# Running sums for the attention tails, and ScalarE weighing both copies of x, in a one-layer hybrid decoder step

## The chip, the cores and the metric

The kernel runs on one core of a Trainium2 chip. The metric is the device time of one execution in microseconds (us), the median of several. The engines are called as the profile calls them: PE is TensorE (matrix products; PEld its weight loads), DVE is VectorE, ACT is ScalarE, POOL is GpSimd, SP is SyncE. Each engine runs its own queue of instructions in order, and the engines wait for each other by semaphores.

## The reference, cut to what matters

One inference step of a decoder layer for 512 prompt tokens and 8 sample tokens: a half-step SwiGLU network, a mixing layer with three branches (a Mamba-2 state-space branch "SSD", a short convolution, stick-breaking attention), and another SwiGLU network. The change touches two of the branches.

Stick-breaking attention, for each head (8 heads of 64) and each block of 128 queries, over all key blocks up to its own:

```python
log_beta = jax.nn.log_sigmoid(z)
log_keep = jnp.where(mask, jax.nn.log_sigmoid(-z), 0.0)
log_tail = lax.cumsum(log_keep, axis=3, reverse=True) - log_keep
weights = jnp.exp(jnp.where(mask, log_beta + log_tail, -jnp.inf))
```

The tail of key j is the sum of the softplus of z over all later keys: those of j's own block that come after it, and all keys of every later block.

SSD, in chunks of 128 tokens, uses two weighted copies of the convolved x, one with weight `dt` (for the output inside the chunk) and one with weight `dt * to_end` (for the chunk's state):

```python
xd = xh * dt[..., None]
y_diag = jnp.einsum("bclsg,bclsge,bcsgep->bclgep", cb, decay, xd)
chunk_states = jnp.einsum("bclgn,bclge,bclgep->bcgepn", bc, to_end, xd)
```

## The kernel before

Everything is laid out with features on the 128 partitions and the 520 tokens along the free axis. All dense products are split in three: a weight unit of 1024 x 128 arrives by DMA (SP's queue) in `stage`, ACT rounds it to `w_hi` (`round_unit`, line 436), DVE makes the rest `w_lo` (`rest_unit`, line 441), and PE multiplies hi by hi, hi by lo and lo by hi (`multiply_unit`, line 462: 48 matmuls of 260 columns for a unit). Two units' weights are kept at a time, four in `stage`.

**Attention** is a loop over four tiles of two heads each. In a tile PE runs eight units, `unit(0)` to `unit(7)`, and between them the attention's own small products. The scores of head e lie in 1280 columns: key block 0 with 512 queries at column 0, block 1 with 384 at 512, block 3 with 128 at 896, block 2 with 256 at 1024. Part n = 0 is columns 896 to 1280, part n = 1 is 0 to 896. For each head, ACT takes three functions of the scores (`softplus_log`), DVE makes the masked softplus `spl` (`softplus`), ACT rounds it to `spl_hi` (`softplus_high`, line 751), DVE makes `spl_lo` (`softplus_low`, line 1112). PE then makes the tails in `tails(e)`: for each key block a product with the triangle `after_r` (line 1758), and for each pair of a block and a later block a product with `ones_r` (line 1764), each once for hi and once for lo. DVE subtracts the tails (`take_tail`, line 1121), ACT exponentiates (`weights`), DVE masks (`mask_weights`), and PE's `values` multiplies with v. PE's order is unit(5), tails(0), unit(6), tails(1), unit(7), values. The order on DVE and ACT is written out by hand, with the weight units' `round_unit` and `rest_unit` between the steps.

**SSD** is a loop over eight tiles. For tile t+1, PE turns x into PSUM (`turn`); DVE makes `xd` (`tile_xd`, line 1321, one instruction of 512 columns); ACT waits for it and makes `xde` (`weigh_states`, line 858, eight instructions of 64 columns). DVE also runs the state recurrence (`hin`, line 1347), multiplies decays (`csb`, `gbuf`, lines 1356 and 1359), and rests the weight units; PE runs 12 row blocks of dense units per tile (a unit has eight), the state products (line 1924) and the y products (lines 1940 and 1944), which wait for `gbuf`.

Of the kernel before, what the change touches and what calls it, by code (L numbers as in the profile page):

```python
# [14 lines left out]
F32 = mybir.dt.float32  # L15
# [5 lines left out]
ds = bass.ds  # L21
# [105 lines left out]
def build(nc, ins, outs):  # L127
    ctx = ExitStack()
    with ctx:
# [42 lines left out]
        def plan(at, *tenants):  # L172
# [29 lines left out]
        qr, kr, vr, qh, kh, v_tok, zb, lg, spl, strict, spl_hi, spl_lo, _ = plan(  # L202
# [3 lines left out]
            ("spl_hi", [P, 2, SCORES], F32R), ("spl_lo", [P, 2, SCORES], F32R))  # L206
# [100 lines left out]
        def signal(name, n):  # L307
            signals.append(Signal(sem(name), n))
            return signals[-1]
# [12 lines left out]
        sp_made = signal("sp_made", 4)  # L322
        sp_hi_ready = signal("sp_hi_ready", 4)
        sp_ready = signal("sp_ready", 4)
# [332 lines left out]
        def _(act):  # L657
# [72 lines left out]
            with act.Fori(0, SB_T) as t:  # L730
# [17 lines left out]
                def softplus_high(e, n):  # L748
                    part = SCORE_PARTS[n]
                    act.wait_ge(sp_made.sem, sp_made.now(t, 2 * e + n))  # L750
                    nc.scalar.activation(spl_hi[:, e, part], spl[:, e, part], ACT.Copy).then_inc(sp_hi_ready.sem, 1)

# [19 lines left out]
                softplus_high(0, 1)  # L772
                softplus_log(1)
                weights(0)
                softplus_high(1, 0)
                softplus_high(1, 1)
                round_unit(U_ATT + 7, up, DT)
# [73 lines left out]
            def weigh_states(t):  # L851
                act.wait_ge(xd_ready.sem, xd_ready.now(0, t))
                act.wait_ge(dt_end_made, 1)
                act.wait_ge(states_ready.sem, states_ready.now(0, t - 1))
                for c in range(CH):
                    for e in range(2):
                        at = P * c + HD * e
                        last = nc.scalar.activation(xde[:, c, HD * e:HD * e + HD], ps[:, turned_bank(t), at:at + HD],
                                                    ACT.Copy, scale=dt_end[:, c, 2 * t + e:2 * t + e + 1])
                last.then_inc(xde_ready.sem, 1)  # L860

# [107 lines left out]
        def _(dve):  # L969
# [97 lines left out]
            with dve.Fori(0, SB_T) as t:  # L1067
                link.loop(t, 2 * 3 + 1)
# [40 lines left out]
                def softplus_low(e, n):  # L1109
                    part = SCORE_PARTS[n]  # L1110
                    dve.wait_ge(sp_hi_ready.sem, sp_hi_ready.now(t, 2 * e + n))
                    nc.vector.tensor_tensor(spl_lo[:, e, part], spl[:, e, part], spl_hi[:, e, part].bitcast(F32),
                                            ALU.subtract).then_inc(sp_ready.sem, 1)
# [36 lines left out]
                softplus_low(0, 1)  # L1150
                log_beta(0)
                take_rest(4, zs[:, ds(2 * t + 1, 1), :])
# [6 lines left out]
                softplus_low(1, 1)  # L1159
                mask_weights(0)  # L1160
                take_rest(5, xb[:, ds(3 * t, 1), 3:3 + T])
                rest_unit(U_ATT + 7, up, DT)
# [155 lines left out]
            def tile_xd(t):  # L1318
                dve.wait_ge(xs_turned.sem, xs_turned.now(0, t))
                turned = ps[:, turned_bank(t), :].rearrange("p (c h d) -> p c h d", c=CH, h=2)  # L1320
                nc.vector.tensor_tensor(xd[:, t % 2, :, :].rearrange("p c (h d) -> p c h d", h=2), turned,
                                        dt_tok[:, :, 2 * t:2 * t + 2].unsqueeze(3).broadcast_to([P, CH, 2, HD]),
                                        ALU.mult).then_inc(xd_ready.sem, 1)

            tile_xd(0)
# [89 lines left out]
            for t in range(SSD_T):  # L1415
# [15 lines left out]
                if t < SSD_T - 1:  # L1431
                    tile_xd(t + 1)
# [241 lines left out]
        def _(pe):  # L1674
# [48 lines left out]
            with pe.Fori(0, SB_T) as t:  # L1723
# [26 lines left out]
                def tails(e):  # L1750
                    if e:
                        pe.wait_ge(tail_taken.sem, tail_taken.now(t, 0))
                    for j in reversed(range(CH)):
                        if j in (3, 1):
                            pe.wait_ge(sp_ready.sem, sp_ready.now(t, 2 * e + (j == 1)))
                        at = SCORE_AT[j]
                        for n, part in enumerate((spl_hi, spl_lo)):
                            mm = nc.tensor.matmul(flat[:, 2048 + at:2048 + at + SCORE_W[j]], after_r[:, :],
                                                  part[:, e, at:at + SCORE_W[j]], start=n == 0,
                                                  stop=j == CH - 1 and n == 1)  # L1760
                        for later in range(j + 1, CH):
                            skip = P * (later - j)
                            for n, part in enumerate((spl_hi, spl_lo)):
                                mm = nc.tensor.matmul(flat[:, 2048 + at + skip:2048 + at + SCORE_W[j]], ones_r[:, :],
                                                      part[:, e, SCORE_AT[later]:SCORE_AT[later] + SCORE_W[later]],
                                                      start=False, stop=later == CH - 1 and n == 1)
                    mm.then_inc(tail_summed.sem, 1)
# [273 lines left out]
```

## Time and profile before

| | us |
|---|---|
| median of 3 runs (range) | 1434.86 (1432.54 to 1435.57) |
| time of the profiled execution | 1434.89 |
| span of the profiled execution | 1432.8 |
| PE busy | 1413.9 |
| DVE busy | 781.0 |
| ACT busy | 497.4 |
| the four attention tiles | 401 to 640 |
| the eight SSD tiles | 790 to 892 |

The span is the time from the first to the last instruction; some 2.1 us lie around it. PE is the engine that is nearly always busy, so the waits of PE and the pieces of the chain that are not PE's are what to look at. A start in the timeline is when an instruction begins on the engine; PE's matmuls overlap, so the distance between two starts says what one costs.

### The profile page before, as it was taken

To read this page: it belongs to the slowest core of one execution; us is meant where nothing else is said; L and a number is where in the kernel's file an instruction comes from. 1 tells how busy PE (TensorE), PEld (TensorE's weight loads), DVE (VectorE), ACT (ScalarE), POOL (GpSimd) and SP (SyncE) were. 2 spreads that over 40 slices of the span, in tenths; PEclk is the share of its full clock that TensorE was granted. 3 is DMA by queue.
4 is the path that set the end of the run, shared out by engine and by line. 5 is a ranking of instruction groups with operands and counts; after the bars stand their busy time and mean duration, and the time that the engine had idled before them with its cause. 6 is when DMAs were issued, how large, how long until landed. Compare 5 with 4: busy or idle time off the path is not lost.

```text
span 1432.8 us, 28577 instructions
## 1 busy us (share of the span) xinstructions
PE 1413.9 (99%) x11704; PEld 1386.5 (97%) x11704; DVE 781.0 (55%) x977; ACT 497.4 (35%) x714; POOL 174.5 (12%) x188
## 2 busy tenths in 40 slices
PE   8999999999999999999999999999999999999999
PEld 8999999999999999999998899999999999999999
DVE  5444444433347567475887899775555554443222
ACT  5223222221235435252232765643232222222111
POOL 1000000011100000007700110110146530000000
PEclk9999999999999999999999999999999999999999
DMA  6333333333332223329966765555358753323322
GB/s 180 91 99 89 88 88 92 90 107 117 104 99 80 77 59 88 95 71 304 314 192 192 205 173 153 173 173 181 89 160 210 217 154 94 88 86 94 95 84 83
DMA packets 271289, 187.29 MB, mean 131 GB/s; under 512 B 8080, under 2 KB 248176, under 8 KB 271104
## 3 DMA queue, kind: packets, MB, share of 16 engines
q1 hardware_dynamic: 258848, 151.56, 36.1%
q0 software_dynamic: 8928, 28.56, 7.3%
q10 hardware_dynamic: 3456, 6.39, 1.2%
q8 instruction: 38, 0.62, 0.2%
q14 instruction: 19, 0.16, 0.0%
HBM read 162.42 MB, written 17.77 MB: 126 GB/s over the span
## 4 chain that ended last, share of the span: by engine, by line
PE 81%; DVE 9%; ACT 3%; issue 3%; DMA 2%; SPq 2%; DVEq 0%; ACTq 0%
PE ps L462 75%; PE ps L1970 2%; DVE w_lo L441 2%; DMA stage<-in_w_in 1%; DVE spl L1105 1%; PE ps L1746 1%; DVE hin L1347 1%; DVE gbuf L1359 1%; DVE csb L1356 1%; SPq L560 1%; PE ps L1775 1%; SPq L562 1%; DMA gates_kept<-prod 1%; PE ps L1940 1%; PE ps L1734 0%
## 5 line engine op out<-in xcount | busy, mean ns | idle before, releaser
L462 PE MATMUL ps<-xg_hi,w_hi 128*128 128x260 f32 x2512 | 513.8, 286 | 4.0 <-issue 2.2
L462 PE MATMUL ps<-xg_hi,w_lo 128*128 128x260 f32 x2512 | 506.5, 283 | 0.0
L462 PE MATMUL ps<-xg_lo,w_hi 128*128 128x260 f32 x2512 | 505.6, 283 | 0.0
L441 DVE TENSOR_TENSOR w_lo<-stage,w_hi 128x1024 fp32r<-128x1024 f32 (+1 forms) x229 | 294.0, 1284 | 254.6 <-ACT w_hi L436 249.7
L462 PEld LDWEIGHTS ps<-xg_hi,w_hi 128*128 128x128 f32 x2512 | 388.0, 189 | 13.3 <-issue 9.2
L462 PEld LDWEIGHTS ps<-xg_hi,w_lo 128*128 128x128 f32 x2512 | 387.7, 189 | 0.0
L462 PEld LDWEIGHTS ps<-xg_lo,w_hi 128*128 128x128 f32 x2512 | 386.9, 188 | 0.0
L436 ACT ACTIVATE w_hi<-stage 128x1024 fp32r<-128x1024 f32 (+1 forms) x229 | 237.1, 1037 | 321.9 <-PE ps L462 246.2
L462 PE MATMUL ps<-hid_hi,w_hi 128*128 128x260 f32 x704 | 141.9, 283 | 0.0
L462 PE MATMUL ps<-hid_hi,w_lo 128*128 128x260 f32 x704 | 141.5, 282 | 0.0
L462 PE MATMUL ps<-hid_lo,w_hi 128*128 128x260 f32 x704 | 141.3, 282 | 0.0
L462 PEld LDWEIGHTS ps<-hid_lo,w_hi 128*128 128x128 f32 x704 | 108.6, 188 | 0.0
L462 PEld LDWEIGHTS ps<-hid_hi,w_hi 128*128 128x128 f32 x704 | 108.4, 188 | 0.0
L462 PEld LDWEIGHTS ps<-hid_hi,w_lo 128*128 128x128 f32 x704 | 108.3, 188 | 0.0
L698 ACT ACTIVATE hid_hi<-prod 128x520 f32 (+1 forms) x44 | 28.2, 640 | 181.9 <-DVE prod L1011 181.9
L696 ACT ACTIVATE silu<-silu 128x520 f32<-128x520 f32 x44 | 28.1, 639 | 168.3 <-DVE silu L990 168.3
L990 DVE TENSOR_TENSOR silu<-ps,rstd 128x520 f32<-128x520 f32 x44 | 30.8, 700 | 79.0 <-PE ps L462 74.6
L1011 DVE TENSOR_TENSOR prod<-ps,silu 128x520 f32<-128x520 f32 x44 | 30.8, 700 | 65.1 <-PE ps L462 65.0
L1014 DVE TENSOR_TENSOR hid_lo<-prod,hid_hi 128x520 f32 (+1 forms) x44 | 36.3, 826 | 40.6 <-ACT hid_hi L698 40.6
L1024 DVE SCALAR_TENSOR_TENSOR x<-ps,x 128x520 f32<-128x520 f32 x24 | 16.8, 700 | 53.7 <-PE ps L462 53.7
L1568 POOL TENSOR_TENSOR pages<-pages,qb 128x1024 f32<-128x1024 f32 x16 | 40.1, 2532 | 14.5 <-DMA pages<-in_cache_sb_k 14.5
L1531 POOL COPY sumsq<-sq 128x520 f32<-128x520 f32 x2 | 1.2, 620 | 310.2 <-ACT sq L666 310.2
(306 smaller groups left out, 1420.3 us busy)
## 6 DMA issues: line engine op xcount, KB each, us to landing
stage<-in_w_in SPq DMA_DIRECT2D x69, 512.0 KB, 5.3
stage<-in_ffn_w_gate SPq DMA_DIRECT2D x44, 512.0 KB, 3.8
stage<-in_ffn_w_up SPq DMA_DIRECT2D x44, 512.0 KB, 3.7
stage<-in_ffn_w_down SPq DMA_DIRECT2D x32, 448.0 KB, 3.6
stage<-in_ffn_w_down SPq DMA_DIRECT2D x16, 512.0 KB, 3.8
pages<-in_cache_sb_k SPq DMA_DIRECT2D x32, 256.0 KB, 4.7
pages<-in_cache_sb_v SPq DMA_DIRECT2D x32, 256.0 KB, 3.7
gates<-gates_kept POOLq DMA_DIRECT2D x24, 260.0 KB, 4.0
```

The source lines that it names most:

```text
L436: nc.scalar.activation(high(u0)[:, 0:kt, :], stage[:, s, 0:kt, :], ACT.Copy).then_inc(hi_ready, 1)
L441: nc.vector.tensor_tensor(low(u0)[:, 0:kt, :], stage[:, s, 0:kt, :], high(u0)[:, 0:kt, :].bitcast(F32), ALU.subtract).then_inc(unit_split, 1)
L462: mm = nc.tensor.matmul(out[:, h, :], wt[:, k, :], v[:, h * HALF:(h + 1) * HALF], start=start and k == 0 and n == 0, stop=stop and k == kt ...
L560: page = sp.value_load(table[0:1, ds(i * (SLOTS * PAGES) + b * PAGES + p, 1)], min_val=0, max_val=cache.shape[1] - 1)
L696: nc.scalar.activation(silu[:, :], silu[:, :], ACT.Silu).then_inc(silu_ready, 1)
L698: nc.scalar.activation(hid_hi[:, ds(h, 1), :], prod[:, :].unsqueeze(1), ACT.Copy).then_inc(hid_hi_ready, 1)
L990: return nc.vector.tensor_tensor(dst, acc(o), halves(rstd[:, :]), ALU.mult)
L1011: nc.vector.tensor_tensor(halves(prod[:, :]), acc(o), halves(silu[:, :]), ALU.mult).then_inc(acc_read, 1)
L1014: nc.vector.tensor_tensor(hid_lo[:, ds(h, 1), :], prod[:, :].unsqueeze(1), hid_hi[:, ds(h, 1), :].bitcast(F32), ALU.subtract).then_inc(hid ...
L1024: nc.vector.scalar_tensor_tensor(halves(x[:, c, :]), acc(o), factor, halves(x[:, c, :]), ALU.mult, ALU.add).then_inc(acc_read, 1)
L1568: last = nc.gpsimd.tensor_tensor(half, half, query.unsqueeze(1).broadcast_to(pair), ALU.mult)
L1970: mm = nc.tensor.matmul(acc(o + n)[:, h, :], wt[:, r, 4 * n + k, :], v[:, 8 + 4 * n + k, h * HALF:(h + 1) * HALF], start=k == 0 and m == 0 ...
```

## The change

It has two parts.

1. In attention, DVE adds the softplus sums of the later key blocks in place (`run_sums`: first 128 columns, then 256 that use the result), ACT rounds them to `run_hi` (`run_high`, two instructions), DVE makes `run_lo` (`run_low`, two instructions). `tails` first makes the four pairs of triangle products, then waits once for the running sums, then multiplies ones with five blocks of 128, 128, 128, 128 and 256 columns, instead of six of 128, 256, 128, 384, 256 and 128, each hi and lo. On DVE `run_low(0)` stands behind `log_beta(0)`; for the second head, `rest_unit(U_ATT + 7)` stands between `run_sums(1)` and `run_low(1)`, and `mask_weights(0)` moves behind it. On ACT `run_high(0)` stands ahead of `softplus_log(1)`, and `run_high(1)` ahead of `round_unit(U_ATT + 7)`.
2. In SSD, for tiles 1 to 7, DVE's `tile_xd` is gone. ACT's `weigh_states` makes `xde` as before, and then `xd` by eight more instructions of 64 columns. Tile 0 stays on DVE.

The diff, without the hunks that only allocate `run_hi` and `run_lo` and change the count of DVE's chained steps in the loop from 7 to 9 (eight leading spaces taken off each line):

```diff
@@ -319,9 +320,9 @@
 z_biased = signal("z_biased", 4)
 log_ready = signal("log_ready", 4)
 sums_rounded = sem("sums_rounded")
-sp_made = signal("sp_made", 4)
-sp_hi_ready = signal("sp_hi_ready", 4)
-sp_ready = signal("sp_ready", 4)
+sp_made = signal("sp_made", 6)
+sp_hi_ready = signal("sp_hi_ready", 6)
+sp_ready = signal("sp_ready", 6)
 tail_summed = signal("tail_summed", 2)
 tail_taken = signal("tail_taken", 2)
 w_exped = signal("w_exped", 2)
@@ -747,8 +748,17 @@

         def softplus_high(e, n):
             part = SCORE_PARTS[n]
-            act.wait_ge(sp_made.sem, sp_made.now(t, 2 * e + n))
+            act.wait_ge(sp_made.sem, sp_made.now(t, 3 * e + n))
             nc.scalar.activation(spl_hi[:, e, part], spl[:, e, part], ACT.Copy).then_inc(sp_hi_ready.sem, 1)
+
+        def run_high(e):
+            act.wait_ge(sp_made.sem, sp_made.now(t, 3 * e + 2))
+            if e:
+                act.wait_ge(tail_summed.sem, tail_summed.now(t, 0))
+            else:
+                act.wait_ge(tail_summed.sem, tail_summed.before(t, 1))
+            nc.scalar.activation(run_hi[:, 0:256], spl[:, e, 640:896], ACT.Copy)
+            nc.scalar.activation(run_hi[:, 256:384], spl[:, e, 1152:1280], ACT.Copy).then_inc(sp_hi_ready.sem, 1)

         def weights(e):
             act.wait_ge(tail_taken.sem, tail_taken.now(t, e))
@@ -770,10 +780,12 @@
         softplus_high(0, 0)
         round_unit(U_ATT + 6, up, DT)
         softplus_high(0, 1)
+        run_high(0)
         softplus_log(1)
         weights(0)
         softplus_high(1, 0)
         softplus_high(1, 1)
+        run_high(1)
         round_unit(U_ATT + 7, up, DT)
         round_unit(U_ATT + 8, up, DT)
         weights(1)
@@ -849,8 +861,10 @@
                              ).then_inc(decay_ready.sem, 1)

     def weigh_states(t):
-        act.wait_ge(xd_ready.sem, xd_ready.now(0, t))
+        act.wait_ge(xs_turned.sem, xs_turned.now(0, t))
+        act.wait_ge(xd_ready.sem, xd_ready.now(0, t - 1))
         act.wait_ge(dt_end_made, 1)
+        act.wait_ge(y_summed.sem, y_summed.now(0, t - 2))
         act.wait_ge(states_ready.sem, states_ready.now(0, t - 1))
         for c in range(CH):
             for e in range(2):
@@ -858,6 +872,13 @@
                 last = nc.scalar.activation(xde[:, c, HD * e:HD * e + HD], ps[:, turned_bank(t), at:at + HD],
                                             ACT.Copy, scale=dt_end[:, c, 2 * t + e:2 * t + e + 1])
         last.then_inc(xde_ready.sem, 1)
+        for c in range(CH):
+            for e in range(2):
+                at = P * c + HD * e
+                last = nc.scalar.activation(xd[:, t % 2, c, HD * e:HD * e + HD],
+                                            ps[:, turned_bank(t), at:at + HD], ACT.Copy,
+                                            scale=dt_tok[:, c, 2 * t + e:2 * t + e + 1])
+        last.then_inc(xd_ready.sem, 1)

     def copy_state(t):
         act.wait_ge(states_ready.sem, states_ready.now(0, t))
@@ -1108,8 +1129,21 @@

         def softplus_low(e, n):
             part = SCORE_PARTS[n]
-            dve.wait_ge(sp_hi_ready.sem, sp_hi_ready.now(t, 2 * e + n))
+            dve.wait_ge(sp_hi_ready.sem, sp_hi_ready.now(t, 3 * e + n))
             nc.vector.tensor_tensor(spl_lo[:, e, part], spl[:, e, part], spl_hi[:, e, part].bitcast(F32),
+                                    ALU.subtract).then_inc(sp_ready.sem, 1)
+
+        def run_sums(e):
+            dve.wait_ge(sp_ready.sem, sp_ready.now(t, 3 * e + 1))
+            link(nc.vector.tensor_tensor(spl[:, e, 1152:1280], spl[:, e, 1152:1280], spl[:, e, 896:1024], ALU.add))
+            nc.vector.tensor_tensor(spl[:, e, 640:896], spl[:, e, 640:896], spl[:, e, 1024:1280], ALU.add
+                                    ).then_inc(sp_made.sem, 1)
+
+        def run_low(e):
+            dve.wait_ge(sp_hi_ready.sem, sp_hi_ready.now(t, 3 * e + 2))
+            nc.vector.tensor_tensor(run_lo[:, 0:256], spl[:, e, 640:896], run_hi[:, 0:256].bitcast(F32),
+                                    ALU.subtract)
+            nc.vector.tensor_tensor(run_lo[:, 256:384], spl[:, e, 1152:1280], run_hi[:, 256:384].bitcast(F32),
                                     ALU.subtract).then_inc(sp_ready.sem, 1)

         def log_beta(e):
@@ -1148,7 +1182,9 @@
         softplus_low(0, 0)
         rest_unit(U_ATT + 6, up, DT)
         softplus_low(0, 1)
+        run_sums(0)
         log_beta(0)
+        run_low(0)
         take_rest(4, zs[:, ds(2 * t + 1, 1), :])
         dve.wait_ge(v_turned.sem, v_turned.now(t))
         nc.vector.tensor_copy(v_tok[:, :, :], ps[:, 7, :].rearrange("p (c d) -> p c d", c=CH)
@@ -1157,9 +1193,11 @@
         softplus(1)
         softplus_low(1, 0)
         softplus_low(1, 1)
+        run_sums(1)
+        rest_unit(U_ATT + 7, up, DT)
+        run_low(1)
+        take_rest(5, xb[:, ds(3 * t, 1), 3:3 + T])
         mask_weights(0)
-        take_rest(5, xb[:, ds(3 * t, 1), 3:3 + T])
-        rest_unit(U_ATT + 7, up, DT)
         log_beta(1)
         take_rest(6, xb[:, ds(3 * t + 1, 1), 3:3 + T])
         take_tail(1)
@@ -1315,14 +1353,11 @@
     dve.wait_ge(dt_end_made, 1)
     dve.wait_ge(xs_ready.sem, xs_ready.now(NS // SLOTS - 1, SLOTS - 1))

-    def tile_xd(t):
-        dve.wait_ge(xs_turned.sem, xs_turned.now(0, t))
-        turned = ps[:, turned_bank(t), :].rearrange("p (c h d) -> p c h d", c=CH, h=2)
-        nc.vector.tensor_tensor(xd[:, t % 2, :, :].rearrange("p c (h d) -> p c h d", h=2), turned,
-                                dt_tok[:, :, 2 * t:2 * t + 2].unsqueeze(3).broadcast_to([P, CH, 2, HD]),
-                                ALU.mult).then_inc(xd_ready.sem, 1)
-
-    tile_xd(0)
+    dve.wait_ge(xs_turned.sem, xs_turned.now(0, 0))
+    nc.vector.tensor_tensor(xd[:, 0, :, :].rearrange("p c (h d) -> p c h d", h=2),
+                            ps[:, turned_bank(0), :].rearrange("p (c h d) -> p c h d", c=CH, h=2),
+                            dt_tok[:, :, 0:2].unsqueeze(3).broadcast_to([P, CH, 2, HD]),
+                            ALU.mult).then_inc(xd_ready.sem, 1)
     nc.vector.tensor_tensor(xde[:, :, :].rearrange("p c (h d) -> p c h d", h=2),
                             ps[:, turned_bank(0), :].rearrange("p (c h d) -> p c h d", c=CH, h=2),
                             dt_end[:, :, 0:2].unsqueeze(3).broadcast_to([P, CH, 2, HD]),
@@ -1428,8 +1463,6 @@
                                   ).then_inc(yc_sampled, 1)
             nc.vector.memset(scx[:, 0:2], 0.0)
         tile_states(t)
-        if t < SSD_T - 1:
-            tile_xd(t + 1)
         if t % 2:
             sc_unit(it, 1)
             rest_unit(u + 3, 0, DT)
@@ -1752,18 +1785,20 @@
                 pe.wait_ge(tail_taken.sem, tail_taken.now(t, 0))
             for j in reversed(range(CH)):
                 if j in (3, 1):
-                    pe.wait_ge(sp_ready.sem, sp_ready.now(t, 2 * e + (j == 1)))
+                    pe.wait_ge(sp_ready.sem, sp_ready.now(t, 3 * e + (j == 1)))
                 at = SCORE_AT[j]
                 for n, part in enumerate((spl_hi, spl_lo)):
                     mm = nc.tensor.matmul(flat[:, 2048 + at:2048 + at + SCORE_W[j]], after_r[:, :],
                                           part[:, e, at:at + SCORE_W[j]], start=n == 0,
                                           stop=j == CH - 1 and n == 1)
-                for later in range(j + 1, CH):
-                    skip = P * (later - j)
-                    for n, part in enumerate((spl_hi, spl_lo)):
-                        mm = nc.tensor.matmul(flat[:, 2048 + at + skip:2048 + at + SCORE_W[j]], ones_r[:, :],
-                                              part[:, e, SCORE_AT[later]:SCORE_AT[later] + SCORE_W[later]],
-                                              start=False, stop=later == CH - 1 and n == 1)
+            pe.wait_ge(sp_ready.sem, sp_ready.now(t, 3 * e + 2))
+            for at, width, own, sums in ((1024 + P, P, 896, None), (512 + P, P, 1024, None),
+                                         (512 + 2 * P, P, None, 256), (P, P, 512, None), (2 * P, 2 * P, None, 0)):
+                for part, run in ((spl_hi, run_hi), (spl_lo, run_lo)):
+                    moving = part[:, e, own:own + width] if sums is None else run[:, sums:sums + width]
+                    mm = nc.tensor.matmul(flat[:, 2048 + at:2048 + at + width], ones_r[:, :], moving,
+                                          start=False,
+                                          stop=part is spl_lo and at not in (512 + P, P))
             mm.then_inc(tail_summed.sem, 1)

         def values():
```

## Rows read from the trace of the kernel before

**Rows 1.** The page: PE's busy time, and the chain that ended last by engine.
```profile
PE 1413.9 (99%) x11704; PEld 1386.5 (97%) x11704; DVE 781.0 (55%) x977; ACT 497.4 (35%) x714; POOL 174.5 (12%) x188
...
PE 81%; DVE 9%; ACT 3%; issue 3%; DMA 2%; SPq 2%; DVEq 0%; ACTq 0%
```

**Rows 2.** Windows: stretch, its length, busy time (x instructions) by engine, PEclk, DMA share, GB/s.
```profile
400.90:460.90 60.00, 59.90 (x472) 56.17 (x470) 36.59 (x50) 28.15 (x35) 0.00 (x0) 1.00 0.31 89
...
790.00:920.00 130.00, 121.96 (x1124) 118.04 (x1124) 114.18 (x193) 88.54 (x207) 15.15 (x25) 1.00 0.64 176
```

**Rows 3.** Waits of PE, 800 to 893 us: total, times, longest.
```profile
PE ps L1940 <- DVE gbuf L1359: 6.3, 8, 1.8
```

**Rows 4.** Timeline of PE in the first attention tile: start us, us, engine, line.
```profile
441.36 0.22 PE L1764 MATMUL ps<-spl_hi,ones_r 128*128 128x128 f32 x1
...
441.53 0.39 PE L1758 MATMUL ps<-spl_hi,after_r 128*128 128x384 f32 x1
...
442.86 0.33 PE L1764 MATMUL ps<-spl_hi,ones_r 128*128 128x384 f32 x1
...
443.20 0.28 PE L1764 MATMUL ps<-spl_hi,ones_r 128*128 128x256 f32 x1
...
443.74 0.50 PE L462 MATMUL ps<-xg_hi,w_hi 128*128 128x260 f32 x2
...
452.57 0.39 PE L462 MATMUL ps<-xg_hi,w_hi 128*128 128x260 f32 x1
```

**Rows 5.** Timeline of DVE in the first attention tile.
```profile
438.32 0.42 DVE L1099 TENSOR_TENSOR spl<-spl,strict 128x256 f32<-128x256 f32 x1
...
440.27 1.08 DVE L1112 TENSOR_TENSOR spl_lo<-spl,spl_hi 128x896 fp32r<-128x896 f32 x1
441.27 1.48 DVE L1116 SCALAR_TENSOR_TENSOR zb<-zb,lg 128x1280 f32<-128x1280 f32 x1
...
444.12 1.48 DVE L1121 TENSOR_TENSOR zb<-zb,ps 128x1280 f32<-128x1280 f32 x1
...
447.56 0.42 DVE L1099 TENSOR_TENSOR spl<-spl,strict 128x256 f32<-128x256 f32 x1
...
449.01 1.09 DVE L1112 TENSOR_TENSOR spl_lo<-spl,spl_hi 128x896 fp32r<-128x896 f32 x1 [0.55 <-ACT spl_hi L751]
...
451.30 1.22 DVE L441 TENSOR_TENSOR w_lo<-stage,w_hi 128x1024 fp32r<-128x1024 f32 x1
...
457.61 0.76 DVE L1099 TENSOR_TENSOR zb<-zb,strict 128x256 f32<-128x256 f32 x2 [0.21 <-ACT zb L755]
```

**Rows 6.** Timeline of ACT in the first attention tile.
```profile
439.64 0.51 ACT L743 ACTIVATE lg<-zb 128x384 f32<-128x384 f32 x1
...
443.23 1.05 ACT L745 ACTIVATE lg<-lg,one 128x896 f32<-128x896 f32 x1
...
448.02 0.96 ACT L751 ACTIVATE spl_hi<-spl 128x896 fp32r<-128x896 f32 x1 [0.70 <-DVE spl L1099]
448.88 2.00 ACT L436 ACTIVATE w_hi<-stage 128x1024 fp32r<-128x1024 f32 x2
```

**Rows 7.** Groups of DVE and of ACT, 790 to 897 us: busy us, mean ns.
```profile
L1321 DVE TENSOR_TENSOR xd<-ps,dt_tok 128x512 f32<-128x512 f32 x8 | 5.5, 685 | 0.0
...
L858 ACT ACTIVATE xde<-ps,dt_end 128x64 f32<-128x64 f32 x56 | 12.1, 321 | 0.0
```

**Rows 8.** Timeline of PE: the y matmuls of SSD tiles 0, 1, 6 and 7 begin.
```profile
801.56 0.44 PE L1940 MATMUL ps<-gbuf,xd 128*64 128x128 f32 x4 [1.76 <-DVE gbuf L1359]
...
814.67 0.44 PE L1940 MATMUL ps<-gbuf,xd 128*64 128x128 f32 x4 [0.99 <-DVE gbuf L1359]
...
877.97 0.44 PE L1940 MATMUL ps<-gbuf,xd 128*64 128x128 f32 x4 [0.24 <-DVE gbuf L1359]
...
890.48 0.44 PE L1940 MATMUL ps<-gbuf,xd 128*64 128x128 f32 x4 [0.84 <-DVE gbuf L1359]
```

**Rows 9.** Windows (columns as in rows 2): the stretch with the lowest clock.
```profile
730.00:734.00 4.00, 4.00 (x23) 4.00 (x23) 1.59 (x5) 3.54 (x5) 2.18 (x4) 0.57 0.28 99
```

More of the change, by code:

```diff
@@ L200, in build @@
             ("la_t", [SSD_HEADS, T], F32))
-        qr, kr, vr, qh, kh, v_tok, zb, lg, spl, strict, spl_hi, spl_lo, _ = plan(
+        qr, kr, vr, qh, kh, v_tok, zb, lg, spl, strict, spl_hi, spl_lo, run_hi, run_lo, _ = plan(
             end_branch, ("qr", [P, T], F32), ("kr", [P, T], F32), ("vr", [P, T], F32), ("qh", [P, T], F32),
@@ L205, in build @@
             ("lg", [P, 2, SCORES], F32), ("spl", [P, 2, SCORES], F32), ("strict", [P, P], F32),
-            ("spl_hi", [P, 2, SCORES], F32R), ("spl_lo", [P, 2, SCORES], F32R))
+            ("spl_hi", [P, 2, SCORES], F32R), ("spl_lo", [P, 2, SCORES], F32R),
+            ("run_hi", [P, 3 * P], F32R), ("run_lo", [P, 3 * P], F32R))
         pages, q_row, qb, zd, lgd, spd, end_sample = plan(
@@ L1067, in _ @@
             with dve.Fori(0, SB_T) as t:
-                link.loop(t, 2 * 3 + 1)
+                link.loop(t, 2 * 3 + 3)
                 up = 8 * t
```

## Prediction

> **What bounds the kernel now.** I read the page first, for which engine is full: PE is busy for 1413.9 of 1432.8 us, and 81% of the chain that ended last is PE's [rows 1]. So columns taken off PE count in full only if nothing new makes it wait, and every new wait of PE counts in full. Then I read windows of the two stages that the change touches. In an attention tile PE is busy 59.90 of 60.00 us with DVE at 36.59 and ACT at 28.15; in SSD PE is busy 121.96 of 130.00 and DVE 114.18 [rows 2]. The waits of PE say what is missing in SSD: 6.3 us in all, eight waits, each on DVE's `gbuf` [rows 3]. Last I read the timelines, because DVE and ACT are only 61% and 47% busy in attention and yet stand in a long dependent chain (softplus, rounding, rest, tails) that runs just ahead of PE. The reader should see in them that the chain has no slack to give: unit 7 starts at 452.57 [rows 4], and its weights are rested from 451.30 for 1.22 us, until 452.52 [rows 5].
>
> **Attention, what goes.** A pair of ones products (hi and lo) costs 0.17 us at 128 columns (441.36 to 441.53) and 0.34 at 384 (442.86 to 443.20) [rows 4]; between them, about 0.235 at 256. Six pairs cost 3 x 0.17 + 2 x 0.235 + 0.34 = 1.32 us; five pairs (four of 128, one of 256) cost 0.92. That saves 0.4 us per head, 8 x 0.4 = 3.2 us in all.
>
> **Attention, what comes: the first head.** Prices: DVE takes 0.42 us at 256 columns and 1.08 at 896 [rows 5], so 0.29 at 128 by that line. ACT takes 0.51 at 384 and 0.96 at 896 [rows 6], so 0.40 at 256 and 0.29 at 128. Instructions that don't depend on each other overlap by 0.1, and a hand-over costs 0.04 to 0.15. Now along the queue of the first tile:
> - DVE's last rest `spl_lo` runs from 440.27 to 441.35 [rows 5]. `run_sums(0)`: 0.29 + 0.42 and two hand-overs, to 442.15.
> - ACT's `run_high(0)`: 0.40 + 0.29 less the overlap, to 442.8. Meanwhile DVE has begun `log_beta(0)` (1.48 us), which ends at 443.55; `run_low(0)` is queued behind it and ends at 444.25.
> - PE has made the triangle products by 442.4 (they wait until 441.35 for the same rest, then 0.4 for the 384 columns [rows 4] and by the same slope 0.53 for the 512), and waits some 2.0 us, to 444.35. Ones: 0.92, and unit 6 starts at 445.3, not at 443.74 [rows 4]: 1.55 us late.
>
> What queues behind: on ACT, `softplus_log(1)` starts at about 442.7 instead of 439.64 and ends at 447.3 instead of 444.28 [rows 6]. DVE needs its last result at 447.8, so this delay is just hidden. On DVE, `take_tail(0)` now waits for PE until 445.45 instead of 444.12, and the second head's last mask ends at 449.3 instead of 447.98 [rows 5].
>
> **The second head.** ACT's rounding of 896 columns moves from 448.02 [rows 6] to 449.35, DVE's rest from 449.01 [rows 5] to 450.35, ending 451.45. `run_sums(1)` ends at 452.2, `run_high(1)` at 452.85. Here the order costs most: `run_low(1)` stands behind `rest_unit` 7, which waits for ACT's `round_unit` 7, and that now stands behind `run_high(1)` (before, it began at 448.88 [rows 6], hidden under PE's unit 6). So rounding (1.0, the two at 448.88 take 2.00) to 453.8, rest (1.22) to 455.05, `run_low(1)` to 455.6. PE, ready for the ones at 452.45, waits 3.2 us, to 455.7, and unit 7 starts at 456.65 instead of 452.57: 4.1 us late. DVE then has take, mask, `log_beta`, take, `take_tail`, and after ACT the last mask. Before, from the end of unit 7's rest (452.52) to the end of that mask (457.61 + 0.76 [rows 5]) took 5.85; one take and one mask come to stand in it, 0.6 + 0.7, so it ends at 462.7. PE ends unit 7 at 462.6. The tile is 4.2 to 4.4 us longer, take 4.3. PE has no slack in which to win this back, so 4 x 4.3 = **+17.2 us**, the saved columns already counted. Bounds: if each PE wait is 0.3 us less or more than worked out, 14.8 to 19.6.
>
> **SSD.** DVE loses seven instructions of 685 ns [rows 7], 0.60 each in a full queue. ACT gains 7 x 8 of 321 ns, overlapped 1.6 us per tile, and is idle for 130.00 - 88.54 = 41.5 us of the stage, 5.2 per tile [rows 2]; `xde` is still made first, so the state products aren't later. If that cover were gone, 7 x 1.6 = 11 us would be at stake. The gain is bounded by PE's wait in each tile: 1.76 in tile 0, 0.99 in odd ones (tile 1 shown), 0.24 in even ones (tile 6) [rows 8]. Tiles 0, 1, 3, 5 give 0.60 each, tiles 2, 4, 6 only 0.24, then PE itself is the limit: **-3.1 us**. Tile 7 has no `tile_xd` already and shows the shortened period: 890.48 - 877.97 = 12.51 us, where 814.67 - 801.56 = 13.11 with it [rows 8]. Bounds: 2.4 (the odd tiles and tile 0) and 4.2 (all seven in full).
>
> The row says that one DVE instruction (0.69 us) does what ACT does in eight (1.7 us). The Trainium skill ("ScalarE: Activation LUTs", Rules for kernel authors) says to use VectorE, not ScalarE, for a multiply. By that rule the move would be a loss of engine time of 1.0 us per tile, 7 us if ACT were the bound; the row agrees on the price, and only ACT's idle time makes it a gain here.
>
> **The sum.** 1434.89 + 17.2 - 3.1 = 1449.0. The profiled execution (1434.89) stands at the median (1434.86), so nothing is to be shifted.
>
> **The rivals.**
> - *The clock falls in the new waits* (20%). The stretch 730 to 734 ran at a mean clock of 0.57, so it spent most of it at 1.2 instead of 2.4 GHz, which lost 4 x 0.43 = 1.7 us, with PE not idle at all [rows 9]. Against it: the SSD stage, with waits up to 1.8 us, has 1.00 [rows 2, 3]; but 3.2 us is longer than any of them. Once per tile: 4 x 1.7, 1455.8 us; twice, 1462.6. The Trainium skill ("TensorE: Matmul & The Clock Gate", Why this matters for your kernels) warns that idle gaps between bursts of matmuls bring the lower clock back; no wait of this trace is long enough to show it.
> - *The second head's queue order costs nothing* (13%): `round_unit` 7 and `rest_unit` 7 are quick enough to lie beside the rest. Then `run_low(1)` ends at 453.5, unit 7 starts at 454.6, 2.0 us late: 1434.9 + 8 - 3.1 = 1439.8 us. Against it stands the order of both queues.
> - *Faster: the running sums are there before PE needs them* (5%). At PE's one wait for them in `tails` nothing is late, and only the saved columns and SSD's gain are left: 1434.9 - 3.2 - 3.1 = 1428.6 us. It decides if the two waits of a tile together stay under 1.6 us (0.8 of saved columns and 0.8 of SSD's gain per tile); I work out 5.2. In its favour: DVE idles for 40% of a tile. Against: it idles between the steps of this chain, not beside it.
> - *ACT becomes SSD's bound* (7%): its 1.6 us push the next unit's rounding or `conv_tap`, and SSD's gain is gone: 1452 us. For it: ACT's queue is fixed, and its idle time need not lie where the new work comes. Against it: three times as much idle time as new work.
>
> **How the numbers follow.** The sum as worked out holds 55%, with its own range 1445 to 1453 (from the bounds above). The range 1440 to 1457 leaves out the faster case and the upper part of the clock's. This kernel's measurement can tell about 0.2% from no change, 2.9 us. Faster: the third rival, 5%. Same: PE's waits by chance of the size that cancels the gains, 2%. Slower: the rest, 93%.
>
> **What would show it.** In the profile after: PE waits on DVE's `run_low` at the first ones product in `tails`, eight times, alternately about 2.0 and 3.2 us; attention tiles of about 64 us; `softplus_log(1)` some 3 us later on ACT; tiles in SSD alternately 12.5 and 12.1 us apart, with PE's wait for `gbuf` nearly gone in even ones; 56 new ACT instructions of 0.32 us. I am wrong if PE's waits before the ones products are under 1 us, or if DVE or ACT catch up between tiles and the tile's length doesn't grow.

## The result: 18 us slower, as forecast in direction; the tiles' waits hit, the clock came on top

The changed kernel takes 1452.92 us (median of 4 runs, 1451.32 to 1456.14), the kernel before 1435.21 on the same chip (1432.54 to 1435.84). The ratio is 1.0133 with a 95% interval of 1.012 to 1.0145. The forecast was 1449.0, range 1440 to 1457. The medians differ by 17.7 us; the ratio stands for 19.1. The profiled execution, 1454.32 us, lies 1.4 us above the median, so sums read from its trace come out larger: its span is 19.5 us longer than that of the kernel before.

The page of the changed kernel: PE's busy time grew by 7 us, the span by 19.5, so most of the loss is waiting (compare [rows 1]). The busy time holds matmuls that ran at the lower clock.

```profile
PE 1421.3 (98%) x11688; PEld 1392.5 (96%) x11688; DVE 787.5 (54%) x1002; ACT 513.1 (35%) x786; POOL 175.0 (12%) x188
```

The waits of PE from 400 us on (total, times, longest). The first row is new, the second answers to [rows 3], 6.3 us before:

```profile
PE ps L1799 <- DVE run_lo L1146: 16.3, 8, 3.1
PE ps L1975 <- DVE gbuf L1394: 3.4, 5, 1.2
```

PE's timeline in the first attention tile (it answers to [rows 4]). The last triangle product, then the first ones product after its wait, in the first and in the second head:

```profile
442.57 0.40 PE L1791 MATMUL ps<-spl_lo,after_r 128*128 128x512 f32 x1
444.83 0.33 PE L1799 MATMUL ps<-spl_hi,ones_r 128*128 128x128 f32 x1 [1.86 <-DVE run_lo L1146]
...
446.68 0.64 PE L463 MATMUL ps<-xg_hi,w_hi 128*128 128x260 f32 x2
...
454.41 0.40 PE L1791 MATMUL ps<-spl_lo,after_r 128*128 128x512 f32 x1
457.14 0.33 PE L1799 MATMUL ps<-spl_hi,ones_r 128*128 128x128 f32 x1 [2.33 <-DVE run_lo L1146]
...
458.37 0.40 PE L463 MATMUL ps<-xg_hi,w_hi 128*128 128x260 f32 x2
```

DVE and ACT at the second head, in two timelines. They answer to [rows 5] and [rows 6]: the rest of unit 7 waits 1.63 us for ACT, and `run_low(1)` is queued behind it.

```profile
453.26 0.42 DVE L1139 TENSOR_TENSOR spl<-spl 128x256 f32<-128x256 f32 x1
455.32 1.23 DVE L442 TENSOR_TENSOR w_lo<-stage,w_hi 128x1024 fp32r<-128x1024 f32 x1 [1.63 <-ACT w_hi L437]
456.46 0.42 DVE L1144 TENSOR_TENSOR run_lo<-spl,run_hi 128x256 fp32r<-128x256 f32 x1
456.80 0.28 DVE L1146 TENSOR_TENSOR run_lo<-spl,run_hi 128x128 fp32r<-128x128 f32 x1
```

```profile
453.72 0.42 ACT L760 ACTIVATE run_hi<-spl 128x256 fp32r<-128x256 f32 x1 [1.94 <-DVE spl L1139]
454.05 0.29 ACT L761 ACTIVATE run_hi<-spl 128x128 fp32r<-128x128 f32 x1
454.25 1.99 ACT L437 ACTIVATE w_hi<-stage 128x1024 fp32r<-128x1024 f32 x2
```

Windows of the changed kernel (columns as in [rows 2]). After each wait of the first tile the clock fell to 1.2 GHz for 3.2 us:

```profile
445.30:448.50 3.20, 3.20 (x17) 3.20 (x17) 2.27 (x4) 2.48 (x4) 0.00 (x0) 0.51 0.04 10
...
459.10:462.30 3.20, 3.20 (x17) 3.20 (x16) 2.94 (x4) 0.15 (x1) 0.00 (x0) 0.50 0.23 69
```

The end of a tile is best read from the copy of its output on DVE. Its starts in the changed kernel:

```profile
468.29 0.69 DVE L1208 COPY yc<-ps 128x512 f32 x1 [1.62 <-PE ps L1810]
...
534.07 0.69 DVE L1208 COPY yc<-ps 128x512 f32 x1 [1.62 <-PE ps L1810]
...
598.46 0.69 DVE L1208 COPY yc<-ps 128x512 f32 x1 [1.73 <-PE ps L1810]
...
664.34 0.69 DVE L1208 COPY yc<-ps 128x512 f32 x1 [1.62 <-PE ps L1810]
```

Before, these copies start at 461.09, 520.81, 580.54 and 640.26: tiles of 59.72 us. Now the tiles are 66.4 (7.2 later, less 0.5 by which this execution entered the stage later), 65.8, 64.4 and 65.9: 23.6 us more in attention. By windows of 2 us, 10.2 us of full-speed time were lost there to six stretches at the lower clock.

How much of the 23.6 us is the clock's can be read at the end of a tile, where `values` needs both DVE's last mask and the end of PE's unit 7. In the second tile before the change and in the third after it:

```profile
517.32 0.76 DVE L1099 TENSOR_TENSOR zb<-zb,strict 128x256 f32<-128x256 f32 x2 [0.21 <-ACT zb L755]
518.25 2.37 PE L1775 MATMUL ps<-zb,v_tok 128*64 128x512 f32 x16
```

```profile
595.02 0.76 DVE L1120 TENSOR_TENSOR zb<-zb,strict 128x256 f32<-128x256 f32 x2 [0.21 <-ACT zb L765]
595.93 2.37 PE L1810 MATMUL ps<-zb,v_tok 128*64 128x512 f32 x16
```

In both, `values` starts about 0.16 us after the mask's end (518.08 and 595.78). Before, PE's unit 7 ended at the same moment; in the changed kernel's third tile only DVE's mask was waited for. From a tile's start, the copy of the tile before, DVE's chain takes 56.99 us to the end of the last mask before (461.09 to 518.08) and 61.71 after (534.07 to 595.78), 4.7 us more. The third tile, 64.39 us, is that chain and nothing more, though it holds one stretch at the lower clock: that one came ahead of PE's second wait, which only became shorter (1.72 us). In the other three tiles a stretch falls on unit 7, and `values` starts 1.5 us after the mask. So the queues cost **4 x (64.39 - 59.72) = 18.7 us** and the clock the other **4.9 us** of this execution.

SSD gave back what was forecast. The y products of tile 0 begin 22.2 us later than before, those of tile 7 only 19.6 us (910.12 against 890.48 in [rows 8]), and 0.6 us had been gained ahead of tile 0's (its wait is 1.17 instead of 1.76): 3.2 us. In sum: 0.5 + 23.6 in attention, -1.3 in the gate stage between, -3.2 in SSD: 19.6, and 19.5 is what the span shows. The low-clock stretch of [rows 9], which lost 1.7 us, isn't there in this execution; that this is the whole of the 1.3 isn't shown.

### The profile page after: what moved, and what is told of

Same layout as the page of the kernel before. It is cut to its first block, busy times and chain, and to the rows that moved or that the text cites. A ratio compares the mean times of both kernels' runs of the same rounds, so it can differ in the third digit from the quotient of the medians.

```text
span 1452.3 us, 28721 instructions
## 1 busy us (share of the span) xinstructions
PE 1421.3 (98%) x11688; PEld 1392.5 (96%) x11688; DVE 787.5 (54%) x1002; ACT 513.1 (35%) x786; POOL 175.0 (12%) x188
## 4 chain that ended last, share of the span: by engine, by line
PE 83%; DVE 7%; ACT 4%; issue 3%; SPq 1%; DMA 1%; DVEq 0%; ACTq 0%; POOL 0%; POOLq 0%
PE ps L463 75%; PE ps L2005 2%; DVE w_lo L442 1%; PE ps L1799 1%; DMA stage<-in_w_in 1%; DVE spl L1126 1%; ACT w_hi L437 1%; DVE spl_lo L1133 1%; SPq L561 1%; PE ps L1779 1%; PE ps L1810 1%; DVE zd L1255 1%; SPq L563 1%; PE ps L1767 0%; PE ps L1975 0%
```

## The experiments

Each kernel ran against the kernel before on the same chip; that one's median was 1433.3 to 1434.0 us. Differences in microseconds are of medians; the changed kernel is put at 1452.4 us beside them, its ratio of 1.0133 times 1433.33 (with its difference of medians, 17.7 us, it would be 1451.0). "Tile" is the distance of two such copies, 59.72 us before.

### Each part alone

`ssd_only` is the kernel before with part 2, `att_only` the changed kernel with part 2 undone:

```diff
             def weigh_states(t):
-                act.wait_ge(xd_ready.sem, xd_ready.now(0, t))
+                act.wait_ge(xs_turned.sem, xs_turned.now(0, t))
...
-                if t < SSD_T - 1:
-                    tile_xd(t + 1)
```

> Only the SSD part of the change. If DVE's queue was the limit in tiles 0, 1, 3, 5 and PE in 2, 4, 6: 3.1 us less than the kernel before (about 1432), with tile distances alternately 12.5 and 12.1 us. If ACT became the bound or DVE's removed instructions were covered: no change within 1 us.

> Only the attention part. If the two parts are independent: the changed kernel's time plus 3.1 us, about 1456, that is 21 us over the kernel before. If the SSD part pays back something that attention delayed, less than that.

`ssd_only` took 1430.32 us, a ratio of 0.9978 (0.9969 to 0.9987): 3.0 us less. `att_only` took 1456.71, 1.016 (1.0144 to 1.0175): 23.4 us more; expected 21. The parts add up (20.4 against 19.1 or 17.7) within the intervals. The y products in `ssd_only`, PE's timeline (tiles 0, 1, 3 and 7; in the even ones between, PE no longer waits):

```profile
803.27 0.44 PE L1947 MATMUL ps<-gbuf,xd 128*64 128x128 f32 x4 [1.17 <-DVE gbuf L1368]
...
815.77 0.44 PE L1947 MATMUL ps<-gbuf,xd 128*64 128x128 f32 x4 [0.39 <-DVE gbuf L1368]
...
840.35 0.44 PE L1947 MATMUL ps<-gbuf,xd 128*64 128x128 f32 x4 [0.42 <-DVE gbuf L1368]
...
889.53 0.44 PE L1947 MATMUL ps<-gbuf,xd 128*64 128x128 f32 x4 [0.83 <-DVE gbuf L1368]
```

Tile 0's wait went from 1.76 to 1.17 and tile 1's from 0.99 to 0.39 [rows 8]: 0.6 each, one `tile_xd` in a full queue. 815.77 - 803.27 is 12.50 us, the distance that tile 7 had already. The 0.39 belongs to an execution in which the state products of tile 0 came late and left ACT ahead (DVE waited 3.86 us for them). In the changed kernel and in `ssd_rest_first` below, which have the same SSD part, that wait was 2.10, and tile 1 waits 0.58 and 0.56, so there it gains 0.4.

### How much room ACT has in SSD

`ssd_twice` adds eight narrow ACT instructions to each `weigh_states`, ahead of `xd`, into a spare tile:

```diff
+                        nc.scalar.activation(spare[:, 2 * c + e, :], ps[:, turned_bank(t), at:at + 8], ACT.Copy,
+                                             scale=dt_tok[:, c, 2 * t + e:2 * t + e + 1])
```

> The SSD part alone, with eight more ACT instructions (8 columns wide, into a spare tile) ahead of xd in each weigh_states. ACT was idle 5.2 us per tile on the mean, but in places only 1.9 us. If the mean counts: the same 1430 as with the SSD part alone. If the shortest gap counts (tile 0, ahead of copy_state): 1 to 2 us of the 3 us gain are lost.

1431.82 us, ratio 0.9987 (0.9978 to 0.9996): a gain of 2.2 us by medians and 1.9 by the ratio, where `ssd_only` had 3.0. The two intervals overlap, so the times alone don't show the loss. The timeline does. Only tile 1 waits longer; the last row is DVE's state recurrence (`hin`) ahead of it:

```profile
814.23 0.44 PE L1953 MATMUL ps<-gbuf,xd 128*64 128x128 f32 x4 [1.53 <-DVE gbuf L1374]
...
838.79 0.44 PE L1953 MATMUL ps<-gbuf,xd 128*64 128x128 f32 x4 [0.39 <-DVE gbuf L1374]
```

```profile
808.18 1.49 DVE L1362 SCALAR_TENSOR_TENSOR hin<-hin,ch_dec,ps 128x64 f32<-128x64 f32 x6 [2.16 <-ACT hin L880]
```

1.53 against the 0.56 of `ssd_rest_first`, whose tile 0 began alike, is 1.0 us, the whole difference. It comes by way of ACT's `copy_state`, which is queued behind `weigh_states`: DVE waits 2.16 us for it, 1.19 in `ssd_rest_first`, 1.21 in the changed kernel and 1.02 before. So what counts is the shortest gap in ACT's queue (tile 0, 1.85 us before), as the second theory has it, not the mean. There the change already takes the whole gap and 0.2 us more.

### The saved columns by themselves

`columns_only` is the kernel before with five pairs of ones products that read `spl_hi` and `spl_lo`. It makes no running sums, and its tails leave out the sums over more than one later block.

```diff
-                        for later in range(j + 1, CH):
...
+                    for at, width, own in ((1024 + P, P, 896), (512 + P, P, 1024), (512 + 2 * P, P, 1152),
+                                           (P, P, 512), (2 * P, 2 * P, 640)):
```

> The kernel before with the ones products cut to five blocks per head that read the rounded softplus itself: no running sums are made and the tails leave out the sums over more than one later block. So only PE's columns are saved: 1024 per head, 3.2 us in all, if PE is the bound at that place. If the chain of DVE and ACT is the bound there (unit 7 waits for its weights' rest, which waits behind it): less than half of it, within 1.5 us of the kernel before.

1433.65 us, ratio 1.0 (0.9991 to 1.0009); tiles of 59.70. Nothing of the 3.2 us arrives. Two things eat it. The products themselves save less than I worked out: narrow ones in a row start every 0.11 us (0.06 and 0.11 by turns was what I had read in [rows 4]), so the five pairs take 1.23 us in the changed kernel (457.14 to 458.37, above), not 0.92. That leaves about 0.1 us a head of the 0.4, which the times couldn't show in any case. And PE wasn't the bound there, which the rows show: unit 6 waits until DVE has emptied its bank (`take_rest(4)`), and `values` waits for the last mask. The bank is empty at 444.14, and unit 6 follows:

```profile
443.44 0.70 DVE L990 TENSOR_TENSOR zs<-ps,rstd 128x520 f32 x1
```

```profile
444.27 0.50 PE L462 MATMUL ps<-xg_hi,w_hi 128*128 128x260 f32 x2
```

From the first triangle product to unit 6 it is 2.84 us in the kernel before (440.90 to 443.74) and 2.83 here (441.44 to 444.27), though the last narrow product starts 0.17 us sooner (2.43 against 2.60).

### The sums made, but not used

`sums_unused` is `att_only` with PE's products as before the change: DVE and ACT make the running sums in the same places, and PE waits for none of them.

```diff
-                    pe.wait_ge(sp_ready.sem, sp_ready.now(t, 3 * e + 2))
-                    for at, width, own, sums in (...):
+                        for later in range(j + 1, CH):
```

> The changed kernel's attention on DVE and ACT (running sums, their rounding and low part are made, in the same places), with PE's products as before the change, so that PE waits for none of it; SSD as before the change. If PE's wait for the sums is the whole cause: close to the kernel before (within 2 us). If the work on the queues of DVE and ACT costs by itself, since it delays take_tail, softplus_log of the second head, and the rounding and rest of unit 7: unit 7 then still starts 2 to 3 us late in each tile, 8 to 12 us in all, without PE waiting for a sum.

1455.6 us, 1.0157 (1.0142 to 1.0173): 21.6 us more than before, against 23.4 for `att_only`. Without its wait for a sum PE waits almost as long for something else. Its waits, 400 to 670 us:

```profile
PE ps L463 <- DVE xb L1002: 10.2, 4, 2.6
PE ps L463 <- DVE zs L1002: 5.0, 4, 1.3
```

These are `take_rest(5)` and `take_rest(4)`, which empty the banks that units 7 and 6 write. On DVE they stand behind `run_low`. The tiles are 64.9 us long, three of them with a stretch at the lower clock. DVE's chain, from copy to last mask, takes 61.34 us (530.84 to 592.18), nearly the 61.71 of the changed kernel:

```profile
591.42 0.76 DVE L1111 TENSOR_TENSOR zb<-zb,strict 128x256 f32<-128x256 f32 x2 [0.21 <-ACT zb L765]
```

So of the 4.7 us by which the chain grew, 4.35 are there without PE's new wait; the wait is mostly where the loss shows. It is made by what the queues of DVE and ACT hold up. The second theory was right in kind, but its 8 to 12 us were half of what came: in the second tile unit 7 starts 3.8 us late and not 2 to 3, the last mask ends 4.35 us late, and where the clock fell it added 0.8.

### The order on ACT

`round_first` is the changed kernel with one line moved:

```diff
                 softplus_high(1, 1)
-                run_high(1)
                 round_unit(U_ATT + 7, up, DT)
+                run_high(1)
```

> The changed kernel with ACT's rounding of unit 7's weights ahead of its rounding of the second head's running sums. If the second head's longer wait comes from the queue order (rounding and rest of unit 7 between the sums and their low part): the last low part ends 1.7 us earlier in each tile, 7 us in all, and about 1446. If the order is free because the chain of the sums itself is the limit: no change within 1 us.

1442.66 us, 1.0064 (1.0049 to 1.0079): 9.3 us over the kernel before instead of 19.1 (17.7 by medians). ACT's timeline now has the rounding in its former gap, and PE's second wait is 1.38 us:

```profile
450.68 1.04 ACT L437 ACTIVATE w_hi<-stage 128x1024 fp32r<-128x1024 f32 x1
452.72 0.42 ACT L760 ACTIVATE run_hi<-spl 128x256 fp32r<-128x256 f32 x1 [1.00 <-DVE spl L1139]
```

DVE's chain takes 60.04 us (464.17 to 524.21), and three tiles are 62.7 us. That is 1.7 less than the 64.4 of the changed kernel's chain, 6.8 us in all, as expected. The rest of the gain, some 3 us, fits that no stretch at the lower clock follows the second wait any more, so that only one tile is longer than its chain; it wasn't tested by itself.

`low_first` moves `run_low(0)` ahead of `log_beta(0)` on DVE:

```diff
-                log_beta(0)
                 run_low(0)
+                log_beta(0)
```

> The changed kernel with the first head's run_low ahead of log_beta on DVE. PE's first wait gets 0.8 us shorter. If the rest of the tile hangs on DVE's chain and not on PE's first wait: take_tail then starts 0.7 us later than now, since log_beta, take and the copy come after it, and the tile gets no shorter (within 1 us per tile, more likely longer). Rival, each of PE's waits counts by itself: 0.8 us less in each tile, 3 us in all.

1456.32 us, 1.015 (1.0134 to 1.0165), so no faster. DVE's chain is 0.4 us longer in each tile (62.11, from 534.56 to 596.67). PE's first wait is 1.01 us instead of 1.86, and then unit 6 waits 0.93 us for `take_rest(4)`, which now comes later:

```profile
444.19 0.33 PE L1799 MATMUL ps<-spl_hi,ones_r 128*128 128x128 f32 x1 [1.01 <-DVE run_lo L1146]
...
446.52 0.50 PE L463 MATMUL ps<-xg_hi,w_hi 128*128 128x260 f32 x2 [0.93 <-DVE zs L1011]
...
457.11 0.33 PE L1799 MATMUL ps<-spl_hi,ones_r 128*128 128x128 f32 x1 [3.10 <-DVE run_lo L1146]
```

I had foreseen that nothing is gained, but named `take_tail`, not the bank of unit 6, as what would be late.

### The clock

`filled` is the changed kernel with spare matmuls of 128 columns ahead of PE's wait, 18 for the first head and 32 for the second. They write columns of PSUM that nobody reads.

```diff
+                    for _ in range(FILL[e]):
+                        nc.tensor.matmul(ps[:, 6, 384:512], ones_r[:, :], after_r[:, :], start=False, stop=False)
                     pe.wait_ge(sp_ready.sem, sp_ready.now(t, 3 * e + 2))
```

> The changed kernel with 18 (first head) and 32 (second head) matmuls of 128 columns into a spare PSUM region ahead of PE's wait for the running sums, so that PE works through the time in which it waited. Theory of waits and clock: the granted clock stays at 1.00 in the attention tiles, each tile takes about 64.0 us, and the time falls by 5 to 7 us, to about 1447. Rival, the lower clock is caused by something else (DMA, or the narrow products themselves) or costs nothing: the clock dips stay, or the time stays at 1453 or rises with the added work.

The granted clock was 1.00 through all four tiles, and the tiles all 64.5 us, where the changed kernel's vary from 64.4 to 66.4. DVE's chain is the same as without the spare matmuls (61.71 us, 468.50 to 530.21), and `values` starts 0.21 us after the last mask instead of 0.15, since the 32 run slightly past the sums. So 64.4 is the tile at full clock, and the clock's 4.9 us are gone here. The time was 1450.98 us, 1.0123 (1.0107 to 1.0138), only 1.4 us below the changed kernel's 1452.4 (none by medians); expected 1447. The clock's cost is shown by the rows of one execution; its size in whole executions isn't, since it stays within the scatter and the stretches differ from one execution to the next.

`filled_first` has 16 spare matmuls in the first wait alone, `filled_second` 28 in the second alone.

> The changed kernel with 16 spare matmuls in the first head's wait only. If a dip after the first wait is mostly hidden by the second head's wait, and one after the second is not: clock falls only after the second waits, of about 3.1 us, tiles of 64.0 without and 65.8 with a dip, and the time is within 2 us of the changed kernel (1452). Rival, every dip costs its full 1.7 us: about 5 us less.

> The changed kernel with 28 spare matmuls in the second head's wait only. If dips after the first wait are mostly hidden under the second (there PE only fills time) and those after the second cost in full: about 1450, 3 us or so less than the changed kernel, with dips left only after first waits. If all dips cost alike: halfway between the changed kernel and the one with both waits filled.

`filled_first`: 1458.22 us, 1.0165 (1.015 to 1.0181). All second waits are 3.1 us, the clock falls after every one, and two tiles are 65.8 long, as expected; that is 1.4 over 64.4. A third is 67.3: there the low stretch lasted twice as long (588 to 595). The whole is 6 us slower than I expected. In the profiled executions 2.6 us of that lie ahead of the last copy (666.95 against 664.34), which the longer stretch more than covers; where the rest comes from stays open.

`filled_second`: 1455.82 us, 1.0145 (1.013 to 1.0161), where I expected 1450. The clock falls after every first wait; two tiles are 65.4 and 65.5, and a third, with a stretch of twice the length, is 67.0. In the changed kernel the tile with only that stretch was 64.4: there the second wait, left to itself, shrank from 3.1 to 1.7 us and hid the delay. With 28 fixed matmuls in its place nothing shrinks, and the stretch costs 1.0 to 1.1 us. My expectation overlooked that the fill takes away the very cover it was to measure; read so, it shows the cover.

`round_first_filled` joins `round_first` with 16 and 11 spare matmuls.

> The kernel with ACT's rounding of unit 7 ahead, and 16 and 11 spare matmuls in PE's two waits (1.8 and 1.2 us of its 1.9 and 1.4). Theory of the clock: granted clock 1.00 in all attention tiles, every tile 62.6 to 62.8 us, 1 to 3 us less than without the spare matmuls, which lost 5.1 us of full-speed time but hid part of it. Rival, dips cost nothing: the time stays within 0.5 us.

1443.93 us, 1.0074 (1.0058 to 1.0089): not less than `round_first`. Its tiles are all 62.7, and in `round_first` two of three tiles have that length in spite of a low stretch after the first wait; only one is 63.6. The 1 to 3 us expected aren't there, for the reason just given: a stretch with a wait behind it is nearly free, as long as it slows only a unit. In the 63.6 tile it began under the ones products, for whose result DVE's `take_tail` then waited 1.16 us instead of 0.28, and so it reached DVE's chain. The first tile of the changed kernel is such a case too (0.93 us).

### The best of it

`ssd_rest_first` is `ssd_only` with unit 7's rest ahead of the masks on DVE, as the changed kernel has it:

```diff
-                mask_weights(0)
                 take_rest(5, xb[:, ds(3 * t, 1), 3:3 + T])
                 rest_unit(U_ATT + 7, up, DT)
+                mask_weights(0)
```

> The SSD part alone, and in attention DVE's rest of unit 7 ahead of mask_weights(0), as the change has it, with nothing else of the attention part. Unit 7 waits 0.2 us for that rest in each tile of the kernel before; the mask has until values. So 0.2 to 0.3 us per tile, about 1 us less than with the SSD part alone, at the edge of what can be measured; if the chain of masks is the bound instead, nothing.

1430.62 us, 0.9978 (0.9968 to 0.9988), the same as `ssd_only`; tiles of 59.69. PE now starts unit 7 without a wait and waits for the last mask instead:

```profile
458.84 2.38 PE L1782 MATMUL ps<-zb,v_tok 128*64 128x512 f32 x16 [0.24 <-DVE zb L1108]
```

So the attention tile before the change was held by DVE's chain to within 0.3 us at three places at once (unit 6's bank, unit 7's rest, the mask), and relief at one shows up at the next. Part 2 alone beats both kernels, the one before by 0.2%.

## Why the prediction was right, and where not

- **Right: the direction, and nearly the size of attention.** 4.3 us a tile, 17.2 in all, were worked out from the queues, and 4.7 and 18.7 measured where the clock costs nothing. The first wait was worked out as 2.0 and is 1.86; the second as 3.2 and is 3.1 where the clock hasn't fallen before it.
- **Right, and decisive: the queue order at unit 7.** The rival in which it costs nothing stood at 1439.8, 4.9 us over the kernel before. Undoing that order on ACT alone brought 9.3 over it: the changed kernel as it is doesn't have it, and the rival's price was too low as well, with tiles 3.0 us longer instead of 2.0.
- **Right: SSD.** 3.1 forecast, 3.0 measured alone. The reason that ACT covers it was too easy. The mean idle time was misread: the window of [rows 2] runs to 920, past the SSD tiles; from 790 to 892 ACT is busy for 72.93 of 102.00 us, so idle for 3.6 us per tile, not 5.2. And what counted was the shortest gap, which the change used up.
- **Wrong term: the saved columns.** "That saves 0.4 us per head, 8 x 0.4 = 3.2 us in all" is, alone, worth nothing (ratio 1.0), because five pairs take 1.23 us instead of 0.92 and DVE's chain was the bound. The same price is the mis-sized step of the walk through the queues. At full clock (first tile of `filled`, times less the 2.62 us by which DVE's chain is later there) everything is met to 0.05 us up to the end of `run_low(0)`, 444.29 against 444.25. Then `take_tail(0)` of DVE, which waits for the ones products, starts at 445.79 and not at 445.45, and the last mask ends at 463.10 and not at 462.7: these 0.4 us are the 1.5 that the four tiles are off. The faster rival at 1428.6 was thereby wrong too: with the sums hidden there would be only SSD's gain, about 1431.
- **Wrong in its reading: "every new wait of PE counts in full".** `sums_unused` has no such wait and loses 21.6 us. The wait was the visible end of DVE's and ACT's delay.
- **The clock, left out of the sum.** I gave it 20%, as a rival at 1.7 us per tile. It came true: six stretches in the profiled execution, in all four tiles, for 4.9 us in three of them. "3.2 us is longer than any of them" looked at the wrong wait; 1.86 us was often enough. For the profiled execution the account is 14.1 forecast, 1.5 more from the queues, 4.9 from the clock, 0.5 from the later entry, less 1.3 in the gate stage and 0.1 in SSD: 19.6 against the measured 19.5. The median is only 17.7 over, and how much of that is the clock's isn't shown. That the forecast came within 4 us of the measured time owes something to luck, since no term of the sum stood for the clock.
- The Trainium skill ("TensorE: Matmul & The Clock Gate", Why this matters for your kernels) warned of idle gaps between bursts of matmuls; the trace agrees after waits of 3.1 us, each time, and shows it after waits of 1.86 us in some tiles and not in others.

## What to carry to other kernels

An engine that is busy 99% of the time needn't be the bound: if another's dependent chain ends just ahead of it at every hand-over, work taken off the busy engine buys nothing, and small steps put into the chain cost more than their own length, since they hold up what is queued behind them. Follow each queue for what stands behind a new wait, the bank and weight hand-overs of unrelated units included; here one line's order was worth 10 of 19 us (8 of 18 by medians). Whether a full engine is the bound is read at the end of a round: which of the two ends that the next step needs comes last. To see whether a wait is a cause or only the place where a delay shows, keep the work and take away the wait.

## What I had not expected of the hardware

- After a wait of 1.86 us PE's clock fell to 1.2 GHz in some tiles (445.3 to 448.5 us, 0.51) and not in others: in `round_first` the same wait in the first tile was followed by full clock. Over all runs it fell after 12 of 16 such waits (1.85 to 1.87 us) and after all nine of 3.1 us. In `low_first`, where PE waited 1.01 us and, after the ones products, 0.93 again, it fell in two of four tiles. It didn't after the 1.76 us of SSD's tile 0 [rows 2, 8].
- A stretch lasted some 3.2 us and lost about 1.7 us of full-speed work; five of the 30 in the attention tiles of all runs lasted and lost twice that. What it cost was 0 to 1.5 us for a single one, by whether PE had a wait behind it.
- Matmuls of 128 columns in a row start every 0.11 us (the ones products of the changed kernel), where between wider ones every second started after 0.06. 18 spare ones took 2.0 us, 32 took 3.5.
